# One wide fp32 matmul per level in the triangular inverse of a chunked gated DeltaNet, in place of two narrow ones

### What does this kernel compute?

```python
    decay = jnp.exp(jnp.where(causal, gc[..., :, None] - gc[..., None, :], -jnp.inf))
    kb = k * beta[..., None]
    lmat = jnp.where(strict, jnp.einsum('bhncd,bhnsd->bhncs', kb, k) * decay, 0.0)
    amat = lmat + jnp.eye(GDN_CHUNK, dtype=f32)
    rhs = jnp.concatenate([v * beta[..., None], kb * jnp.exp(gc)[..., None]], axis=-1)
    sol = lax.linalg.triangular_solve(amat, rhs, left_side=True, lower=True)
```

### What does the change do?

L is `Pk` and its transpose `Qk` (`Q0`); the inverse so far is `Tt`. Before, a level computed the next power with one matmul, copied it, transposed it and multiplied it into `Tt` with a second matmul, each of 128 columns. Now the transposed power and the inverse so far stand side by side in one tile `pair` (128 x 2 x 128). A level transposes the power's half, copies the result and makes one matmul of 256 columns, whose left half is the next transposed power and whose right half is added to the inverse. The first squaring is done ahead of the loop with a matmul of its own and a copy. The last level multiplies the right half alone. The chain rings go from 8 to 6 tiles, and four rings of two pair tiles are new. A level keeps its four yields; there are two more yields ahead of the loop.

```diff
-        chain_rings = [P.ring([128, 128], F32, "gfc", 8) for _ in range(4)]
+        chain_rings = [P.ring([128, 128], F32, "gfc", 6) for _ in range(4)]
+        prs = [P.ring([128, 2, 128], F32, "gpair", 2) for _ in range(4)]
...
-                Qk, Tt = fr(), fr()
-                P.act(lambda e, Qk=Qk, psB=psB: e.copy(out=Qk[:], in_=psB[:, 0:128]), [psB], [Qk])
-                yield
-                P.dve(lambda e, Tt=Tt, Qk=Qk: e.tensor_tensor(out=Tt[:], in0=gm[:, 7, :], in1=Qk[:], op=ALU.subtract), [gm, Qk], [Tt])
+                Q0, pair = fr(), prs[sl]()
+                P.act(lambda e, Q0=Q0, psB=psB: e.copy(out=Q0[:], in_=psB[:, 0:128]), [psB], [Q0])
+                yield
+                P.dve(lambda e, pair=pair, Q0=Q0: e.tensor_tensor(out=pair[:, 1, :], in0=gm[:, 7, :], in1=Q0[:], op=ALU.subtract), [gm, Q0], [pair])
+                psC = cps()
+                P.mm(psC, psC[:, 0:128], Pk[:], Q0[:], True, True, [Pk, Q0])
+                yield
+                P.act(lambda e, pair=pair, psC=psC: e.copy(out=pair[:, 0, :], in_=psC[:, 0:128]), [psC], [pair])
+                yield
                 for lev in range(1, 6):
                     psC = cps()
-                    P.mm(psC, psC[:, 0:128], Qk[:], Pk[:], True, True, [Qk, Pk])
+                    P.tr(psC, psC[:, 256:384], pair[:, 0, :], idf, [pair])
                     yield
-                    Pn = fr()
-                    P.act(lambda e, Pn=Pn, psC=psC: e.copy(out=Pn[:], in_=psC[:, 0:128]), [psC], [Pn])
+                    Pk = fr()
+                    P.act(lambda e, Pk=Pk, psC=psC: e.copy(out=Pk[:], in_=psC[:, 256:384]), [psC], [Pk])
                     yield
                     if lev < 5:
-                        P.tr(psC, psC[:, 128:256], Pn[:], idf, [Pn])
-                        Qn = fr()
-                    psD = cps()
-                    P.mm(psD, psD[:, 0:128], Pn[:], Tt[:], True, True, [Pn, Tt])
-                    yield
-                    if lev < 5:
-                        P.act(lambda e, Qn=Qn, psC=psC: e.copy(out=Qn[:], in_=psC[:, 128:256]), [psC], [Qn])
-                    Tn = fr()
-                    P.dve(lambda e, Tn=Tn, psD=psD, Tt=Tt: e.tensor_tensor(out=Tn[:], in0=psD[:, 0:128], in1=Tt[:], op=ALU.add), [psD, Tt], [Tn])
-                    yield
-                    Pk, Tt = Pn, Tn
-                    if lev < 5:
-                        Qk = Qn
+                        P.mm(psC, psC[:, 0:256], Pk[:], pair[:].rearrange("p a t -> p (a t)"), True, True, [Pk, pair])
+                        yield
+                        pn = prs[sl]()
+                        P.act(lambda e, pn=pn, psC=psC: e.copy(out=pn[:, 0, :], in_=psC[:, 0:128]), [psC], [pn])
+                        P.dve(lambda e, pn=pn, psC=psC, pair=pair: e.tensor_tensor(out=pn[:, 1, :], in0=psC[:, 128:256], in1=pair[:, 1, :], op=ALU.add), [psC, pair], [pn])
+                        yield
+                        pair = pn
+                    else:
+                        P.mm(psC, psC[:, 0:128], Pk[:], pair[:, 1, :], True, True, [Pk, pair])
+                        yield
+                        Tt = fr()
+                        P.dve(lambda e, Tt=Tt, psC=psC, pair=pair: e.tensor_tensor(out=Tt[:], in0=psC[:, 0:128], in1=pair[:, 1, :], op=ALU.add), [psC, pair], [Tt])
+                        yield
```

### Where does the old version spend its time?

How to read it: one execution, slowest core, us unless ns; L and a number is a source line. 1 busy time by engine, 2 the same in 40 slices (tenths; PEclk the granted TensorE clock), 3 DMA queues, 4 the chain that set the end, 5 groups by cost and what they waited for, 6 DMA issues and landing times.

```text
span 6062.6 us, 69167 instructions; the slowest of 8 cores (6045.7 to 6062.6 us)
## 1 busy us (share of the span) xinstructions
PE 3289.6 (54%) x14956; PEld 1864.0 (31%) x14956; DVE 2252.1 (37%) x5450; ACT 2213.4 (37%) x5620; POOL 882.5 (15%) x923
## 2 busy tenths in 40 slices
PE   2544444217876652444444666666665555654875
PEld 1222222002222221211213455555444444443332
DVE  0122222212333311122214666666656656654223
ACT  0322222116776602322222344443333343432651
POOL 0000000100001130001012221222212122121012
PEclk6665666558888876666666667776666666766887
DMA  8211110111112164111112111111111111111224
GB/s 130 56 37 33 35 34 24 41 31 42 45 44 51 48 182 99 60 45 47 50 38 92 43 47 53 51 53 53 40 60 42 52 48 43 58 45 26 60 65 149
DMA packets 367138, 341.73 MB, mean 56 GB/s; under 512 B 243882, under 2 KB 307020, under 8 KB 366610
## 3 DMA queue, kind: packets, MB, share of 16 engines
q1 hardware_dynamic: 345316, 304.31, 16.7%
q0 software_dynamic: 21424, 33.00, 3.5%
HBM read 279.51 MB, written 90.71 MB: 61 GB/s over the span
## 4 chain that ended last, share of the span: by engine, by line
PE 37%; DVE 15%; DMA 14%; issue 14%; ACT 12%; POOL 5%; SPq 2%; DVEq 1%; ACTq 0%; POOLq 0%; PEldq 0%; PEld 0%
PE psb L103 37%; DVE gfc L103 3%; DMA rbc<-rsd 3%; SPq L103 2%; DVE rp L103 2%; DMA w_in<-w_in 2%; DVE gded L103 2%; ACT junk L103 2%; ACT gfc L103 2%; DVE tmb L103 1%; DMA rsd<-rs 1%; DMA wm<-w_mod 1%; ACT stat L103 1%; ACT L103 1%; POOL tmb L103 1%
## 5 line engine op out<-in xcount | busy, mean ns | idle before, releaser
L103 ACT ACTIVATE pT<-psb 128x512 bf16<-128x512 f32 (+1 forms) x1344 | 689.9, 624 | 515.0 <-PE psb L103 501.3
L103 PE MATMUL psb<-gfc 128*128 128x128 f32 x3200 | 716.1, 337 | 178.9 <-DVE gfc L103 104.2
L103 PE MATMUL psb<-qT,kT 96*128 96x512 bf16 (+3 forms) x1344 | 507.3, 414 | 439.2 <-DMA qT<-s2QB 94.2
L103 PE MATMUL psb<-w_in,hT 128*128 128x512 bf16 (+4 forms) x2240 | 643.1, 456 | 161.7 <-DMA w_in<-w_in 93.2
L103 PEld LDWEIGHTS psb<-gfc 128*128 128x128 f32 x3200 | 593.6, 238 | 268.6 <-issue 251.8
L103 ACT COPY gfc<-psb 128x128 f32<-128x128 f32 x1600 | 412.5, 266 | 576.6 <-PE psb L103 529.5
L103 PE MATMUL psb<-pT,vt 128*128 128x512 bf16 (+1 forms) x1344 | 526.5, 400 | 67.0 <-ACT pT L103 26.3
L103 PE MATMUL psb<-idb,tmb 128*128 128x128 bf16 (+1 forms) x1012 | 130.8, 284 | 794.2 <-DVE tmb L103 314.9
L103 DVE RECIPROCAL rs<-psb 1x512 f32<-1x512 f32 (+3 forms) x72 | 203.2, 2822 | 586.4 <-PE psb L103 577.0
L103 PEld LDWEIGHTS psb<-w_in,hT 128*128 128x128 bf16 x2240 | 258.4, 124 | 461.1 <-issue 353.4
L103 PE MATMUL psb<-idf,gfc 128*128 128x128 f32 x800 | 274.0, 350 | 220.6 <-DVE gded L103 176.4
(11 more groups left out here) (143 smaller groups left out, 5007.8 us busy)
## 6 DMA issues: line engine op xcount, KB each, us to landing
xin<-s2QKV SPq DMA_DIRECT2D x96, 768.0 KB
xt<-xs SPq DMA_DIRECT2D x32, 512.0 KB
xt<-s2X SPq DMA_DIRECT2D x32, 512.0 KB
wm<-w_mod POOLq DMA_DIRECT2D x12, 1024.0 KB, 11.6
s2QKV<-tm SPq DMA_DIRECT2D x48, 256.0 KB
xin<-s0QKV SPq DMA_DIRECT2D x12, 768.0 KB
xin<-s1QKV SPq DMA_DIRECT2D x12, 768.0 KB
rbc<-rsd SPq DMA_DIRECT2D x64, 128.0 KB
```

The costliest lines, as they stand in the source:

```text
L103: self.ops.append(Op(eng, lambda e: getattr(e, name)(*args, **kwargs), [r for r in reads if r is not None], [w for w in writes if w is not ...
```

### What were the times without the change?

| what | before |
|---|---|
| median of 3 runs (us) | 6076.15 (6069.23 to 6098.63) |
| the profiled execution: time, span (us) | 6064.24, 6062.6 |
| span of the slowest / fastest core (us) | 6062.6 / 6045.7 |
| TensorE matmul busy (us, share, instructions) | 3289.6, 54%, 14956 |
| TensorE weight load busy | 1864.0, 31%, 14956 |
| VectorE busy | 2252.1, 37%, 5450 |
| ScalarE busy | 2213.4, 37%, 5620 |
| GpSimd busy | 882.5, 15%, 923 |
| the DeltaNet stage, from the start of the span (us) | 3247 to 5545 |

### What happened to the run time?

Run time went up by 1.3%.

| what | before | after |
|---|---|---|
| median (us), 10 runs each | 6074.67 (6063.48 to 6100.78) | 6155.09 (6145.44 to 6186.89) |
| ratio, 95% interval | | 1.0132 [1.0111, 1.0154] |
| profiled execution: time, span (us) | 6064.24, 6062.6 | 6153.13, 6151.4 |
| the DeltaNet stage, mean of 8 cores (range), us | 2336.7 (2328 to 2347) | 2420.4 (2416 to 2424) |

The kernel is slower by 1.3%, 80 us, where 6108 us had been forecast with 6148 us as the upper bound. All of it lies in the DeltaNet stage, 84 us; the parts around it kept their lengths to a few us (500 us behind it in both). Each comes from one profiled execution of the kernel; its 8 cores lie at most 19 us apart.

A forecast was written before the change was run, and what follows sets the result against it. The prediction took hop latency inside a chain, and queues where four staggered chains meet, to set the DeltaNet stage's pace. It added 32 us (40 x 0.8) to 6076 us for 6108 us, range 6062 to 6148.

The forecast's parts named there:

- no engine is full: In the DeltaNet stage, 2298 us, PE is busy 1417 us, DVE 1388 us, ACT 899 us; hop latency and queues set its pace.
- hidden weight loads: On PE, weight loads are hidden already behind narrow passes; fusing saves some 6 ns a pass, 0.05 us a chain.
- The squaring ahead of the levels: Ahead of the loop, one matmul and one copy add about 0.8 us of latency, showing once a tile: 40 x 0.8 = 32 us.
- the number of rounds stays: Preparation takes some 60 rounds a tile and the four chains 55, now 57, so the number of rounds is unchanged.
- a fused level costs what a narrow one did: In each level the hops stay: the first gets shorter by a pass, the second longer by one.
- The other chains' extra work: In a tile's other three chains, the extra copy and pass mostly fit in idle time; less than half of 120 x 0.3 us lost.
- the shorter instruction streams: Across the kernel, shorter instruction streams give back some 10 us.
- The spacing of the four narrow passes: On PE, four narrow passes run in 0.61 us, so they follow each other at 0.112 us.

### Why was the prediction wrong?

The direction was right, the size was not: 6108 us and at most 6148 us were forecast, 6155.09 us came. **The main cause of the loss is not the added work but where the changed code puts the chains' steps in the recorded order: two empty rounds ahead of the levels, with no instruction, gave 59 of the 84 us that the stage grew by.** A round is one turn of the scheduler, in which each active chain records what stands up to its next `yield`. The steps of the forecast, one by one:

- **That no engine is full and hidden weight loads bring nothing: right.** 100 us of weight loads went away from the stage (1112 to 1012 us) and it grew by 84 us. With each 256-column matmul put back as two of 128 columns, loads and all, the stage took 2421.0 us against 2420.4 us.

- **The squaring ahead of the levels, priced by its work (a matmul, a copy, 0.8 us, once for each of 40 tiles: 32 us), and its two rounds at nothing: the step that failed.** Its work costs nothing that could be seen: the kernel before with the squaring and its two rounds added had a stage of 2393.9 us, with two empty rounds alone 2395.7 us. What costs is the two rounds: they alone, with no instruction, lengthened the stage from 2336.7 to 2395.7 us and the kernel by 1.2%. The same two rounds late in a chain, where a tile's last chain runs alone, made it 2348.6 us. Ahead of the levels, a waiting chain lets three others' recorded steps pass, and each engine keeps the recorded order. For the last chain of a tile nine matmuls and transpositions of the others then stand ahead of its first level instead of five: that level starts 27.8 us into the tile instead of 26.3 us, where the transposition ahead of the rounds starts at 25.2 us in both, and the chain ends at 54.4 us instead of 52.6 us (means of all tiles and cores). The stage grew by 1.47 us a tile, and 1.45 us of it are there; the chain loses 0.4 us more until its end, and as much is regained before the next tile starts. With the rounds late, five stand there again, and the level starts at 26.5 us. That the cost goes with the place of the rounds, and not with any work or with their number, is what the runs show; that it arises by this queueing is read from the traces.

- **That the number of rounds stays, since preparation takes 60 a tile: right, and misleading.** There were 2495 rounds and now 2497. But 78 fewer are of preparation alone and 80 more have four chains. Rounds with four chains grew from 885 to 966 us; those with none fell only from 348 to 331 us. A round is not a unit of time. Nor does the count of rounds by kind give the cost: the kernel with the two late rounds has the same count as the one with the two early ones, and a stage 47 us shorter.

- **That a fused level costs what a narrow one did, since the first hop gets shorter by a pass and the second longer by one: wrong in its place.** With the squaring and the two rounds present in both, narrow levels gave a stage of 2393.9 us and fused ones 2420.4 us, 27 us more. By the traces the step with four passes stands twice ahead of a younger chain's first matmuls, in a stretch where the clock is at its lower level (0.50 in a tile's first 20 us); there each pass more is 0.21 us, and the last chain's transposition comes 0.44 us later. That the gain of the other hop falls where nobody waits for it is argued, not shown: no run moved a pass from one step to the other with the levels otherwise as they were. I had priced passes from rows at the full clock, 0.11 us.

- **Small terms.** The other chains' extra work (less than 18 us) and the shorter instruction streams (10 us back) were named but left out of the sum; with both it would have been up to 8 us higher. The spacing of the four narrow passes, (0.61 - 0.27) / 3, is 0.113 us and not 0.112 us, which changes nothing.

The sum closes: +59 us for the two rounds, -2 us for the squaring's work, +27 us for the fused levels, 84 us measured. The split between the first and the last depends on the order in which they are added: with fused levels but no squaring the stage was 2383.3 us (+47), and 2421.2 us with the two rounds on top (+38). That +47 contains a VectorE write that I had placed behind a transpose and that delayed VectorE by 0.9 us in every tile, so it is no clean price of the fusion. The stage lengths that are compared differ by up to 19 us from core to core and come from one execution each, so differences of a few us mean nothing, the -2 us among them.

Two other causes can be judged by the traces. VectorE is held by GpSimd at other moments in each kernel: its instructions that last over 0.3 us longer than the median of their form lose 107 us in the stage before, 132 us with the early rounds, 117 us with the late ones and 125 us in the changed kernel. But all of these lie in the first 20 us of a tile, and 25.2 us into it, at the last chain's transposition, the kernel with the early rounds is no later than the one before, so they explain none of the 59 us that could be seen. And the granted clock is not lower: its mean over the stage is 0.67 in all of these kernels.

What stays open is why the two early rounds cost 38 us and not 59 us with fused levels, and which part of the fused levels makes the 27 us.

### What carries over to other kernels?

In a software-pipelined loop that is recorded in rounds, a new step costs its place in the recorded order: ask which of the other chains' steps pass it, and whether the last chain of a group gets later by that. Price it by moving empty steps about before the work is written; the same two cost 59 us in one place and 12 us in another. Moving work from one step to the next is neutral only if nobody waits behind the heavier one, so look at who stands there and at the clock of that stretch, not at the stage's mean. The first half of this is shown here, the second is read from traces.

### What did the runs show of the hardware?

A small VectorE instruction can take as long as a large GpSimd one beside it. From the timeline of the changed kernel (start us, length us, engine, instruction):

```profile
4275.68 3.53 POOL L103 TENSOR_TENSOR ytmp<-xin,convw 128x1536 f32<-128x1536 f32 x1 [11.58 <-DVE ycv L103]
4275.85 3.44 DVE L103 TENSOR_SCALAR gfc<-onesf,gb 128x128 f32<-128x128 f32 x1
```

The second takes 0.28 us elsewhere. In the kernel before none of the 160 instructions of that form was held; the kernel with two empty rounds ahead of the levels has seven of them at 3.4 us:

```profile
L103 DVE TENSOR_SCALAR gfc<-onesf,gb x160: 274/280/3444, 3268.2 to 5603.5; 128x128 f32<-128x128 f32 x160
```

Other forms were held there instead, as this row of the kernel before shows, with the GpSimd instruction beside it:

```profile
4226.37 3.52 DVE L103 TENSOR_SCALAR gded<-ycv,s 128x128 bf16<-128x128 f32 x1
4226.39 3.42 POOL L103 TENSOR_TENSOR ytmp<-xin,convw 128x1536 f32<-128x1536 f32 x1 [11.58 <-DVE ycv L103]
```

So a shift of the recorded order also decides which VectorE instruction meets GpSimd's wide ones. The Trainium skill's page "SBUF — State Buffer", section "SBUF: two separate sides", says that a VectorE instruction in a two-port performance mode, or with two SBUF inputs against a GpSimd instruction that reads SBUF, contends with GpSimd for one pair of ports, an exclusive lock held for the whole instruction. The rows agree as to the duration: in the changed kernel both end within 0.1 us of each other (4279.21 and 4279.29). Which of the two held the ports, and in which mode VectorE ran, they don't show.

TensorE's clock followed a pattern inside each tile: over all 8 cores it was 0.50 to 0.52 in the first 15 us, where PE has little to do, 0.97 to 0.99 from 25 to 35 us, with four chains at work, and 0.50 to 0.51 from 50 us on. The kernels before and after differed by at most 0.04 in any stretch of 5 us but one: from 45 to 50 us it was 0.63 before and 0.73 after.
